# Own scans made ahead in the block steps, three up tiles summed together, last down product signalled pair by pair

**Trace summary.** The page is one execution under the profiler, slowest core; times in us unless marked ns, Lnnn a source line. Parts: engine busy times, 40 slices in busy tenths (PEclk is TensorE's granted clock), DMA queues, the critical chain, the costliest instruction groups (busy, mean ns, idle before and its releaser), DMA issues.

```text
span 629.3 us, 9809 instructions; the slowest of 8 cores (623.3 to 629.3 us)
## 1 busy us (share of the span) xinstructions
PE 551.3 (88%) x3824; PEld 494.4 (79%) x3824; DVE 459.2 (73%) x830; ACT 354.8 (56%) x578; POOL 142.8 (23%) x69
## 2 busy tenths in 40 slices
PE   2576999866999998899999988958999999999992
PEld 1224999865788787689888876848999999999991
DVE  1375879678788469899977889884676666776656
ACT  3613766354466979956696481556444555444532
POOL 0011155342000100000000000016455655556600
PEclk9975999986999999988888887869999999999997
DMA  8998468667000539456741591115555556555502
GB/s 249 346 321 284 129 184 228 189 143 234 1 2 2 201 100 314 162 163 200 234 167 59 162 326 58 68 34 167 193 180 179 188 171 198 184 185 170 165 1 67
DMA packets 24974, 103.93 MB, mean 165 GB/s; under 512 B 2528, under 2 KB 6624, under 8 KB 21856
## 3 DMA queue, kind: packets, MB, share of 16 engines
q1 hardware_dynamic: 22912, 95.97, 48.0%
q10 hardware_dynamic: 2016, 7.34, 4.2%
HBM read 99.09 MB, written 1.05 MB: 159 GB/s over the span
## 4 chain that ended last, share of the span: by engine, by line
PE 62%; DVE 16%; DMA 10%; ACT 8%; issue 3%; POOL 1%; SPq 0%; DVEq 0%; ACTq 0%; POOLq 0%
PE psum L1136 18%; PE psum L1013 12%; PE psum L1149 10%; DMA wmod<-in_w_mod 7%; PE psum L905 4%; PE psum L1044 4%; PE psum L1089 3%; PE psum L1024 2%; PE psum L991 2%; PE psum L970 2%; DMA x_tokens<-in_x_tokens 1%; DVE swapped L1255 1%; DVE turned L1252 1%; DVE row_max L1376 1%; DVE wxr_lo L1297 1%
## 5 line engine op out<-in xcount | busy, mean ns | idle before, releaser
L551 POOL TENSOR_TENSOR stream_lo<-stream_raw,stream_hi 128x1024 fp32r<-128x1024 f32 x41 | 99.3, 2442 | 284.5 <-DVE h_lo L1648 209.4
L1136 PE MATMUL psum<-h_hi,stream_hi 128*128 128x258 f32 x352 | 101.7, 289 | 7.0 <-DVE h_lo L1648 7.0
L1136 PE MATMUL psum<-h_lo,stream_hi 128*128 128x258 f32 x352 | 100.8, 286 | 0.0
L1136 PE MATMUL psum<-h_hi,stream_lo 128*128 128x258 f32 x352 | 100.8, 286 | 0.0
L1665 DVE TENSOR_TENSOR act<-silu_gate,conv_val 128x256 f32<-128x256 f32 x22 | 44.0, 1999 | 52.7 <-ACT silu_gate L847 52.5
L1136 PEld LDWEIGHTS psum<-h_hi,stream_hi 128*128 128x128 f32 x352 | 68.1, 193 | 7.7 <-issue 7.5
L798 ACT ACTIVATE stream_hi<-stream_raw 128x1024 fp32r<-128x1024 f32 x66 | 67.3, 1051 | 10.3 <-PE psum L1149 8.0
L1136 PEld LDWEIGHTS psum<-h_lo,stream_hi 128*128 128x128 f32 x352 | 68.5, 195 | 0.0
L1136 PEld LDWEIGHTS psum<-h_hi,stream_lo 128*128 128x128 f32 x352 | 68.0, 193 | 0.0
L1013 PE MATMUL psum<-x_unit_hi,wxr_hi 128*128 128x256 f32 x224 | 67.2, 300 | 0.0
L1013 PE MATMUL psum<-x_unit_hi,wxr_lo 128*128 128x256 f32 x224 | 66.4, 296 | 0.0
(11 more groups left out here) (290 smaller groups left out, 1369.9 us busy)
## 6 DMA issues: line engine op xcount, KB each, us to landing
stream_raw<-in_stream SPq DMA_DIRECT2D x66, 512.0 KB, 4.4
wmod_rest<-in_w_mod SPq DMA_DIRECT2D x8, 2048.0 KB, 10.9
win_raw<-in_w_in SPq DMA_DIRECT2D x14, 512.0 KB, 7.4
x_tokens<-in_x_tokens ACTq DMA_DIRECT2D x14, 512.0 KB, 6.3
x_unit<-in_x_units SPq DMA_DIRECT2D x7, 1024.0 KB, 13.3
wmod<-in_w_mod SPq DMA_DIRECT2D x3, 2048.0 KB, 27.9
gate_w<-in_gates SPq DMA_DIRECT2D x11, 512.0 KB, 8.7
x_own<-in_x_own SPq DMA_DIRECT2D x4, 1046.0 KB, 13.1
```

Source lines behind the costliest of these rows:

```text
L551: nc.gpsimd.tensor_tensor(s_lo[c][:], s_raw[raw_at(n)][:], s_hi[c][:].bitcast(F32), ALU.subtract).then_inc(s_slo["pool"], 1)
L1136: mm = pe.matmul(psum[:, bank, 0:EXT], w_part[c][:, kt, :], x_part[:, kt, :], start=(kt == 0 and w_part is s_hi and x_part is h2_hi), stop ...
```

**Old kernel.**

| what | value |
|---|---|
| time, median of 3 runs | 630.18 us (630.03 to 630.57) |
| the profiled execution | 631.07 us |
| its span on the slowest core (core 4) | 629.3 us |
| spans of the other cores | 623.3 to 628.9 us |
| mean granted TensorE clock | 0.91 of full speed |
| TensorE busy | 551.3 us (88%) |
| VectorE busy | 459.2 us (73%) |
| ScalarE busy | 354.8 us (56%) |
| last chain: TensorE, VectorE, DMA, ScalarE | 62%, 16%, 10%, 8% |

**Reference program.**

```python
def linear_scan(a, u, h0):
    def combine(l, r):
        return l[0] * r[0], r[0] * l[1] + r[1]
    a_cum, b_cum = lax.associative_scan(combine, (a, u), axis=1)
    return a_cum * h0[:, None, :] + b_cum
...
    for d in range(2):
        a_c, u_c = rglru_coeffs(x_ctx, w_a[d], b_a[d], w_i[d], b_i[d], lam[d])
        a_l, u_l = rglru_coeffs(x_lat, w_a[d], b_a[d], w_i[d], b_i[d], lam[d])
        ...
        h_c = linear_scan(a_c, u_c, h0)
        h_l = linear_scan(a_l, u_l, h_c[:, -1])
        ...
        y_lat = y_lat + h_l
...
    rnn_l = jax.nn.gelu(xg) * y_l
    out_l = jnp.concatenate([rms_norm(rnn_l, gn_rnn), rms_norm(a_l, gn_attn)], axis=-1) @ w_out
...
def conv_ffn(h, w_up, conv_w, conv_b, w_down):
    u = dwconv(h @ w_up, conv_w, conv_b, FFN_CONV_LEFT)
    gate, val = jnp.split(u, 2, axis=-1)
    return (jax.nn.silu(gate) * val) @ w_down
```

**Change tried.** Three parts. First, the scans over the core's own tokens are made in block steps 2 to 5 with a start of zero, the decays' running products are made there too (a scan with inputs of zero and a start of one), and all are multiplied by the GELU gate; when the states are known, two fused multiply-adds per tile give the recurrent output. Second, the first gate tile, the first value tile and the second gate tile of the up projection are summed together, input tile by input tile, instead of one after the other. Third, the last down product signals after each pair of output tiles (one PSUM bank), and VectorE takes each pair as it comes, where it waited for the whole product.

```diff
@@ -361,7 +361,7 @@
         s_att = sem("attention_part_in_psum")
         s_raw_sem = [sem(f"stream_landed{i}") for i in range(RAW_RING)]
         s_shi, s_slo = sem("stream_hi_ready"), {"pool": sem("stream_lo_pool_ready"), "dve": sem("stream_lo_vector_ready")}
-        s_used = sem("stream_tile_used")
+        s_used, s_down = sem("stream_tile_used"), sem("down_pair_in_psum")
         s_wo = [sem(f"w_out_landed{i}") for i in range(OUTS)]
         s_x1add = sem("x1_squares_added")
         s_xe, s_x1, s_x1sq, s_x1sum, s_x1ms, s_x1rt = (sem(n) for n in ("x_ext_landed", "x1_ready", "x1_squared", "x1_sums_in_psum", "x1_mean_square_ready", "x1_root_ready"))
@@ -1129,9 +1129,6 @@
                     if j >= 2:
                         pe.wait_ge(s_cv if kind == "v" else s_cg, j - 1)
                     for kt in range(KD):
-                        if n == POSITION["g", 0]:
-
-                            pe.wait_ge(s_h2lo, kt + 1)
                         for w_part, x_part in ((s_hi, h2_hi), (s_hi, h2_lo), (s_lo, h2_hi)):
                             mm = pe.matmul(psum[:, bank, 0:EXT], w_part[c][:, kt, :], x_part[:, kt, :],
                                            start=(kt == 0 and w_part is s_hi and x_part is h2_hi), stop=(kt == KD - 1 and w_part is s_lo))
@@ -1147,11 +1144,27 @@
                         for i, (w_part, x_part) in enumerate(((s_hi, act_hi), (s_hi, act_lo), (s_lo, act_hi))):
 
                             mm = pe.matmul(dst, w_part[c][:, m, :], x_part[j % 2][:], start=(j == 0 and i == 0 and m % 2 == 0), stop=(j == FT - 1 and i == 2 and m % 2 == 1))
-                    mm.then_inc(s_used, 1)
-
+                        if j == FT - 1 and m % 2 == 1:
+                            mm.then_inc(s_down, 1)
+                    if j < FT - 1:
+                        mm.then_inc(s_used, 1)
+
+                together = ("g", 0), ("v", 0), ("g", 1)
+                for kind, j in together:
+                    pe.wait_ge(s_slo["dve"], LO_COUNT[POSITION[kind, j]])
+                for kt in range(KD):
+                    pe.wait_ge(s_h2lo, kt + 1)
+                    for kind, j in together:
+                        c, bank = cut_at(POSITION[kind, j]), 2 * (kind == "v") + j % 2
+                        for w_part, x_part in ((s_hi, h2_hi), (s_hi, h2_lo), (s_lo, h2_hi)):
+                            mm = pe.matmul(psum[:, bank, 0:EXT], w_part[c][:, kt, :], x_part[:, kt, :],
+                                           start=(kt == 0 and w_part is s_hi and x_part is h2_hi), stop=(kt == KD - 1 and w_part is s_lo))
+                        if kt == KD - 1:
+                            mm.then_inc(s_used, 1)
                 for j in range(FT):
-                    up("g", j)
-                    up("v", j)
+                    for kind in ("g", "v"):
+                        if (kind, j) not in together:
+                            up(kind, j)
                     if j >= 1:
                         down(j - 1)
                 down(FT - 1)
@@ -1502,6 +1515,41 @@
                     for t in range(RT):
                         dve.scalar_tensor_tensor(oT[:, t], oT[:, t], col("gn", RT + t), rst[:], ALU.mult, ALU.mult).then_inc(s_mn, 1)
 
+                def zero_row():
+                    return silu_c[:, 2 * KD:2 * KD + 1].broadcast_to([P, EXT - 1])
+
+                def own_scan(d, dst, inputs, first):
+
+                    w = (slice(1, EXT), slice(0, EXT - 1))[d]
+                    edge = (slice(0, 1), slice(EXT - 1, EXT))[d]
+                    v.did(dve.memset(dst[:, :, edge], first))
+                    for t in range(RT):
+                        u = inputs[:, t, w] if inputs is not None else zero_row()
+                        if d == 0:
+                            v.did(dve.tensor_tensor_scan(dst[:, t, w], a_own[0][:, t, w], u, first, ALU.mult, ALU.add))
+                        else:
+                            u = u[:, ::-1] if inputs is not None else u
+                            v.did(dve.tensor_tensor_scan(dst[:, t, w][:, ::-1], a_own[1][:, t, w][:, ::-1], u, first, ALU.mult, ALU.add))
+                    v.settle()
+
+                def own_part(j):
+
+                    if j == 2:
+                        dve.wait_ge(s_u, 4)
+                        own_scan(0, xg, u_own[0], 0.0)
+                    if j == 3:
+                        own_scan(1, mix_sq, u_own[1], 0.0)
+                        v.did(dve.tensor_tensor(xg[:], xg[:], mix_sq[:], ALU.add))
+                    if j == 4:
+                        v.did(dve.tensor_tensor(u_own[0][:], xg[:], gel[:], ALU.mult))
+                        own_scan(0, u_own[1], None, 1.0)
+                    if j == 5:
+                        v.did(dve.tensor_tensor(a_own[0][:], u_own[1][:], gel[:], ALU.mult))
+                        v.settle()
+                        own_scan(1, u_own[1], None, 1.0)
+                    if j == 6:
+                        v.did(dve.tensor_tensor(a_own[1][:], u_own[1][:], gel[:], ALU.mult))
+
                 def attention_half(m):
 
                     dve.wait_ge(s_att, m + 1)
@@ -1535,6 +1583,8 @@
                         scan(1)
                     if j == 1:
                         mean_mix(0)
+                    if j < UNITS - 1:
+                        own_part(j)
                     convolve(2 + j)
                     if j == UNITS - 1:
                         take_modulation()
@@ -1566,6 +1616,7 @@
                 dve.wait_ge(s_modx, 1)
                 v.did(dve.scalar_tensor_tensor(aff2[:], mod2[:, 2 * KD:3 * KD], 1.0, col("g2n", 0, KD), ALU.add, ALU.mult))
                 dve.wait_ge(s_xe, 16)
+                own_part(UNITS - 1)
                 for m in range(4):
                     attention_half(m)
                 input_scale(LAST_PASS)
@@ -1582,24 +1633,17 @@
                 v.did(dve.scalar_tensor_tensor(h_b[:], h[:, :, UNIT - 1], col("sel_b", 1), h_b[:], ALU.mult, ALU.add))
                 v.settle()
 
-                y, y_b = i_ring
-                dve.wait_ge(s_u, 4)
-                dve.wait_ge(s_gel, 1)
-                v.did(dve.tensor_copy(y[:, :, 0:1], h_f[:].unsqueeze(2)))
-                v.did(dve.tensor_copy(y_b[:, :, EXT - 1:EXT], h_b[:].unsqueeze(2)))
-                for t in range(RT):
-                    w = slice(1, EXT)
-                    v.did(dve.tensor_tensor_scan(y[:, t, w], a_own[0][:, t, w], u_own[0][:, t, w], h_f[:, t:t + 1], ALU.mult, ALU.add))
-                    w = slice(0, EXT - 1)
-                    v.did(dve.tensor_tensor_scan(y_b[:, t, w][:, ::-1], a_own[1][:, t, w][:, ::-1], u_own[1][:, t, w][:, ::-1], h_b[:, t:t + 1], ALU.mult, ALU.add))
-                    v.settle()
-                    v.did(dve.tensor_tensor(y[:, t], y[:, t], y_b[:, t], ALU.add))
-                    v.settle()
-                    dve.tensor_tensor(y[:, t], y[:, t], gel[:, t], ALU.mult).then_inc(s_rnn, 1)
-                    if t < 2:
-                        attention_half(4 + 2 * t)
-                        attention_half(5 + 2 * t)
-
+                y = i_ring[0]
+                front = {}
+                for i in range(RT + 1):
+                    if i < RT:
+                        front[i] = v.did(dve.scalar_tensor_tensor(u_own[0][:, i], a_own[0][:, i], h_f[:, i:i + 1], u_own[0][:, i], ALU.mult, ALU.add))
+                    if i >= 1:
+                        t = i - 1
+                        v.settle(front[t])
+                        dve.scalar_tensor_tensor(y[:, t], a_own[1][:, t], h_b[:, t:t + 1], u_own[0][:, t], ALU.mult, ALU.add).then_inc(s_rnn, 1)
+                for m in range(4, KD):
+                    attention_half(m)
                 add_square(1)
                 add_square(2)
                 add_square(3)
@@ -1672,8 +1716,8 @@
                     dve.tensor_tensor(act_lo[j % 2][:], act32[j % 2][:], act_hi[j % 2][:].bitcast(F32), ALU.subtract).then_inc(s_act, 1)
 
 
-                dve.wait_ge(s_used, len(STREAM))
                 for m in range(KD):
+                    dve.wait_ge(s_down, m // 2 + 1)
                     dve.scalar_tensor_tensor(x_ext[:, m, 0:OWN], psum[:, 4 + m // 2, (m % 2) * OWN:(m % 2 + 1) * OWN], mod2[:, 3 * KD + m:3 * KD + m + 1],
                                              x1[:, m, 1:1 + OWN], ALU.mult, ALU.add).then_inc(s_x2, 1)
                 token_rstd(0, OWN, s_x2sum, s_x2ms, s_x2rt)
```

**Outcome.** The kernel now needs 3.0% more time.

| | before | after |
|---|---|---|
| median | 630.11 us (629.3 to 630.57, 4 runs) | 649.54 us (649.11 to 649.73, 4 runs) |
| ratio | | 1.0303 (95% interval 1.0267 to 1.034) |
| the profiled execution | 631.07 us | 649.73 us |
| its span on the slowest core | 629.3 us (core 4) | 647.9 us (core 5) |
| TensorE busy | 551.3 us | 575.5 us |

What follows compares the result with a forecast made beforehand. TensorE's 20.0 us period bounds block steps 2 to 5; the change was to make VectorE the limit. From 630.2 us, +3.9 (own scans), +2.7 (joint sum) and -1.0 (pairwise signals) gave 635.8 us, between 631.0 and 640.0.

Steps and rivals of the forecast that it cites:

- the sum: Whole kernel: 630.2 + 3.9 (own scans) + 2.7 (joint sum) - 1.0 (pairwise signals) = 635.8 us.
- Own scans: Block steps 2 to 5: 15.3 us of added VectorE work against 10.3 us of waiting; net +3.9 us.
- The shorter end: Chain from the states to the first recurrent tile: about three products replace two scans and two products, gaining 1.1 us.
- Joint sum: Start of feed-forward part: gaps filled, some 0.4 us, but late first gate tile delays first down product: +2.7 us.
- Pairwise signals: Kernel end: the eight final square sums start about 1 us earlier, still taking 3.73 us of TensorE: -1.0 us.
- The rival: Steps absorb VectorE's work, SiLU starts as before; only gains of 1.1, 0.4, 1.0 stay: 627.7 us; chance of faster 0.12.

**Why the prediction was wrong.**

The prediction was 635.8 us, between 631.0 and 640.0; measured were 649.5 us. It said slower, and slower it was, but for another reason than the ones it gave, which is luck in good part: on core 5 everything that it added up came to 0.6 us instead of the 5.6 us forecast.

**The main cause of the loss was not in the sum.** On the first chip TensorE's granted clock in the feed-forward part fell from 1.00 to 0.81 on the cores that set the time. From the first to the last down product core 5 took 193.74 us where it took 175.36, 18.4 of the 19.0 us by which that core ended later. TensorE was busy throughout in both, with 420 products in 50 us before and 377 after. The failing step is that the prediction treated the length of the feed-forward part as given, and summed only shifts of its start and end: a term of 18.4 us was put at nothing, without a reason. The profile held a warning: the clock was 0.81 on all eight cores for the whole of the block steps and 1.00 in the feed-forward part, with TensorE busy all the time in both, so the kernel had two clocks for much the same kind of work and nothing in it tied the 1.00 to the feed-forward part.

The trace shows where the time went. That it goes with the change is seen from the repeated runs on the first chip, 629.3 to 630.6 us before and 649.1 to 649.7 us after; what set it off is not settled. On cores 4 to 7 the 0.81 came 4 to 5 us after the clock had come back to 1.00 from 0.50, which it had fallen to in a pause of over 4 us, and the joint sum of the three up tiles made that pause. But on cores 0 to 3 the stretch of 0.81 began near 378 us, ahead of the joint sum; with the own scans alone, on the other chip, a core fell from 1.00 to 0.81 with no such pause; and on cores 0 to 3 the clock differed between the two kernels already at 266 us, before the first work of the change.

**Own scans: the mechanism held, the size was off.** The step said that 15.3 us of added work against 10.3 us of waiting would bring VectorE 5.0 us late into the serial tail, and that the shorter end of the chain would give 1.1 us back. VectorE's waits in the block steps did vanish on core 5, and its last chain began at 367.98 us instead of 365.21, 2.8 us late. The mis-sized term is the work: four scans in a row took 2.43 us where 2.69 had been taken, and a product delayed the next instruction by 1.15 us, so that four sets and three products make some 13.2 us instead of 15.3. The shorter end gave 1.2 us. The first recurrent product came 1.6 us later instead of 3.9; on the eight cores it came between 0.3 us earlier (core 4, the slowest before) and 4.0 us later, so core 5 is one case of a wide spread. The 36 products that follow were 1.2 us shorter, at a clock of 0.81 where they had begun at 0.56, which no term had. On the other chip, where block steps without the own scans run at 18.5 us instead of 20.0 because TensorE's clock is higher, the own scans alone cost 8.2 us (5.3 to 11.1). VectorE's 20.6 us per step did not follow that clock: with the own scans the first recurrent product lay between 386.0 and 391.0 us on either chip. The slack that was to hide the work was TensorE's slowness.

**Joint sum: the mechanism held.** A delay of 2.7 us of the first down product was forecast, because ScalarE takes the first gate tile only when all three are done and has its copies and the table load ahead of SiLU. From the first up to the first down product core 5 took 19.30 us instead of 17.02, 2.3 us more, and the joint sum alone cost 2.8 us on the other chip (1.9 to 3.8), and 4 to 5 us when it was measured again. With SiLU moved ahead of the copies it was 1.5 us (0.5 to 2.6).

**Pairwise signals: the size held.** One microsecond was forecast for VectorE taking each pair of the last down product as it comes. On core 5 the square sums begin 3.09 us after the last down product's start, where they began 4.10 us after it. From there to the end another 1.0 us was gained, 0.3 of it in the sums themselves, 3.47 us instead of 3.74; the rest has no cause shown here.

**The rival** had VectorE's work absorbed in the steps, SiLU starting as before, and 627.7 us as the time. Neither chip shows that: TensorE's pause ahead of the first down product grew from 1.5 to 4.4 us on core 5.

How much the change would have lost on the first chip at an unchanged clock can only be estimated. On core 5 the parts make 0.6 us. In one execution of the changed kernel two cores that kept a mean clock of 0.90 and 0.91 ended at 629.3 and 629.9 us, where the same two had taken 624.1 and 625.7 in the trace before; that is some 5 us on cores that had been ahead, and hardly more than the 629.3 us of the slowest core before. So the 5.6 us of the sum are not borne out for the slowest core there. On the other chip the whole change cost 8.1 us (5.1 to 11.2), most of it from the own scans, and 2.4 us (1.3 to 3.5) without these.

**What to carry to other kernels.**

Slack that an engine has because TensorE runs at a lowered clock is not free: work put there costs nothing only as long as TensorE stays slow, and here the same scans delayed what follows by 1.6 us on core 5 where a step took 20.0 us, and by 7.7 us where it took 18.5. Before a sum is made of shifts alone, read the granted clock stage by stage on all cores; where a kernel has dense stages at two clocks, put the faster stage's length at the slower clock into the range, since the fast stage of one kernel was a slow one in the next, and on half the cores the clock had parted before any changed work. A tile that another engine waits for should not be finished last for the sake of a fuller TensorE: some 0.4 us of filled gaps (the first 27 up products of core 5 took 5.94 us instead of 6.36) was paid with a first down product that came 2.3 us later behind the first up product.

**What the runs showed of the hardware.**

The clock of 0.81 comes and goes in long stretches on the first chip. Before, it began on cores 0 to 3 near 264 us and on cores 4 and 5 near 268 us, and ended near 426 and 430 us. After, cores 4 to 7 had it from about 266 to 428 us and again from about 445 to 607 us, and cores 0 and 1 from 378 to 538 us: 160 to 163 us each time, with short falls to 0.50 in between. Cores 2 and 3 had it from 378 to 606 us, some 229 us. The stretch that ended near 607 us did so with TensorE busy in every one of the 4 us on both sides of it. On the other chip cores 0 to 3 had stretches of about 15 us instead, so that 0.81 and 1.00 alternate through the feed-forward part, while cores 4 to 7 had 0.81 there in all nine traces, from 438 to 454 us on and until 606 to 618 us.

The page "TensorE: Matmul & The Clock Gate" of the Trainium skill, in the section on the HAM clock gate, tells of a third state of the clock, 13/16 or 81% of full speed, that a peak-current limit sets for a whole die once three of its cores run dense matmuls, and that is held as long as the load lasts. The level agrees with the 0.81 of these rows. The rest does not hold here: the kernel before ran its feed-forward part on all eight cores at 1.00 from 450 to 600 us, the lowered clock ended near 607 us under an unchanged load, and cores 0 and 1 left it at 538 us while cores 2 and 3 of the same die kept it until about 606 us.
